# Head loop of a streaming encoder step: the low halves of the streamed weights are made by VectorE, one step behind each evacuation, and none of them there by GpSimd

## The chip, the core and the metric

The kernel runs on one core of a Trainium2 chip. The metric is the device time of one execution in microseconds (us); lower is better. TensorE (PE in the rows) multiplies, VectorE (DVE), ScalarE (ACT) and GpSimd (POOL) do elementwise work, and SyncE (SP) issues most of the DMAs. PEld is TensorE's weight load, which overlaps its matmuls.

## What is computed

One layer over 544 frames (512 of a new stream, 32 of a running one), all in float32, with a model width of 2048:

```
h = rms_norm(x);  z = h @ w_in          # w_in 2048 x 9216, as 72 units of 128 columns
conv branch : GLU -> causal depthwise conv, width 31 -> LayerNorm -> swish -> w_conv_out
attn branch : q, k: rms_norm and rotary; (softmax1 - lambda * softmax2) @ v; rms_norm -> w_attn_out
x = x + (sigmoid(gate_c) * conv + sigmoid(gate_a) * attn) @ w_out
x = x + peer(rms_norm(x))               # product-key retrieval over 16384 single-neuron experts
```

## The kernel before

The weights stream through SBUF as 368 **units** of 128x2048 float32 (1 MB each), in two slots. A product keeps float32 accuracy by splitting both operands into a high half in the short fp32r type and a low half that holds the rest: `w_hi` is a copy of `w_raw` by ScalarE (L752), `w_lo` is `w_raw - w_hi`, and TensorE adds three products per tile: high by high, high by low, low by high. So unit n can start when `lo_ready` has counted its low half. Its high half can be made when TensorE is done with unit n-2, whose slot it takes, and the load of unit n+2 is issued by SyncE when the low half of unit n is made.

The **head loop** (the first 72 units, 9 for each of 8 heads, two heads in one round of the loop, "even" and "odd") computes `z` and everything of attention and convolution. For step i = 0 to 8 of a head TensorE runs the unit's product (L1682; 96 matmuls) and, at fixed places between the blocks of the product, small pieces for the head: sums of squares for the norms (L1694, `stats`), rotations, scores (L1747), transposes of the mixed probabilities (L1763, L1766; before the last of them a tiny matmul at L1732), and products with the values (L1776). TensorE works in order, so a piece whose input is late holds the unit behind it.

VectorE also works in order, and its code in the head loop is written out by hand. Per unit it evacuates the result from PSUM to `zb` (`evac`, L1094 and L1092). In steps 0 and 1 it turns q and k (`rope`, a reciprocal at L1099 and seven short instructions); in steps 3 to 7 it works through five groups of scores, `att_max` (L1122, L1125, L1128) and `att_mix` (L1136 to L1141); from step 4 on it runs the 31 taps of the convolution (L1161, L1164, each a pass over 128x574); at the end of a head it norms the attention output (`o_norm`, L1169 to L1177). Between these pieces it makes 26 **turns** per pair of heads (L1057): a turn transposes one unit of the expert table from `u_in` to `u_out`. Both have two buffers: SyncE stores `u_out` to DRAM in four DMAs (`u_rows`) after each turn, and turn t has to wait until the store of turn t-2 has landed.

GpSimd makes the low half of a unit in four quarters of 128x512 (`lo`, L687): all those of the head loop and part of the later ones, 147 units in all; units 0 and 1 are made ahead of the loop. Later in the program VectorE makes low halves too, whole, with `split` (L1050).

Of the kernel before, what the change touches and what calls it, by code (L numbers as in the profile page):

```python
# [45 lines left out]
NZ, NA, NC_, NO, NQ, NU, NV = 72, 8, 8, 16, 8, 128, 128  # L46
U_ATT = NZ
U_OUT = NZ + NA + NC_
U_PQ = U_OUT + NO
U_PU = U_PQ + NQ  # L50
U_PV = U_PU + NU
UNITS = U_PV + NV
ZPH = 9
# [26 lines left out]
TOPK_UNITS = 8  # L80
# [33 lines left out]
def build(nc, w_all, x_t, consts, late, params, lams, keys_t, past_k, past_v, hist,  # L114
          y_t, k_t, v_n, cst_p, cst_s):
    ctx = ExitStack()
    with ctx:
# [236 lines left out]
        def slot(j):  # L354

            return j if j < SLOTS else (j - SLOTS + SA) % SLOTS
# [316 lines left out]
        @block.gpsimd  # L673
        def _(pool):
            pool.memset(u[:, 0:HIST], 0.0).then_inc(u_zeroed, 1)

            def lo_whole(w, slot):
                pool.wait_ge(hi_ready, w + 1)
                pool.tensor_tensor(w_lo[:, slot, :], raw[:, slot, :], w_hi[:, slot, :].bitcast(F32), ALU.subtract)\  # L679
                    .then_inc(lo_ready, 1)  # L680

            def lo(w, slot, nth):

                pool.wait_ge(hi_ready, w + 1)
                for q in range(4):
                    cols = slice(q * UNITW // 4, (q + 1) * UNITW // 4)
                    ins = pool.tensor_tensor(w_lo[:, slot, cols], raw[:, slot, cols], w_hi[:, slot, cols].bitcast(F32), ALU.subtract)  # L687
                    if q < 3:
                        ins.then_inc(lo_part, 1)
                    else:  # L690
                        pool.wait_ge(lo_part, nth)
                        ins.then_inc(lo_ready, 1)

            for k in range(1, KD, 2):
                pool.wait_ge(x_loaded[k // 4], 16)
                pool.tensor_tensor(xsq[:, k, :], xs[:, k, :], xs[:, k, :], ALU.mult).then_inc(xsq_pool, 1)
                if k == KD // 2 - 1:
                    lo_whole(0, 0)
            lo_whole(1, 1)
            made = 0  # L700
            for w0, w1 in ((2, U_PQ + 2), (U_PQ + 3, U_PU + TOPK_UNITS - 1), *((U_PU + TOPK_UNITS * t, U_PU + TOPK_UNITS * (t + 1) - 1)
                                                                   for t in range(1, TT)), (U_PU + TOPK_UNITS * TT, U_PU + U_G0 + 1)):
                pool.wait_ge(lo_ready, w0)
                w = w0
                if w % 2:
                    lo(w, 1, 3 * made + 3)
                    w, made = w + 1, made + 1
                pairs = (w1 - w) // 2
                if pairs:
                    with pool.Fori(0, pairs) as v:  # L710
                        for n in range(2):
                            lo(v * 2 + (n + w), n, v * 6 + 3 * (made + n + 1))
                w, made = w + 2 * pairs, made + 2 * pairs
                if w < w1:
                    lo(w, 0, 3 * made + 3)
                    made += 1

            def fetch(j):

                if j >= NG:  # L720
                    pool.wait_ge(row_taken, j - NG + 1)
                table = u_rows.rearrange("c b i q n -> (c b i) (q n)") if j < SLOTS else v_rows.rearrange("g c p d -> (g c p) d")
                pool.indirect_dma_start(rows[j % NG][:, :], None, table,  # L723
                                        bass.IndirectOffsetOnAxis(v_idx[:, slot(j):slot(j) + 1], 0))\
                    .then_inc(row_loaded[j % NG], 16)

            pool.wait_ge(idx_ready, 1 + BG)
            for s in u_stored:
                pool.wait_ge(s, 64 * NKEY // 2 + 1)
            pool.wait_ge(scores_taken, TT)  # L730
            pool.wait_ge(chosen, TT)
            for j in range(SLOTS):
                if j == 2:
                    pool.wait_ge(h2g_ready, 1)
                fetch(j)
            pool.wait_ge(rows_stored, 16 * NV)
            for j in range(SLOTS, 2 * SLOTS):
                fetch(j)
# [276 lines left out]
        def _(dve):  # L1015
# [31 lines left out]
            def split(un, slot):  # L1047
                dve.wait_ge(hi_ready, un + 1)
                dve.wait_ge(lo_ready, un)
                V.tensor_tensor(w_lo[:, slot, :], raw[:, slot, :], w_hi[:, slot, :].bitcast(F32), ALU.subtract)\  # L1050
                    .then_inc(lo_ready, 1)

            def turn(hp, i):

                dve.wait_ge(u_loaded[i % 2], hp * (8 * UZ) + 16 * (i // 2 + 1))
                dve.wait_ge(u_stored[i % 2], hp * (32 * UZ) + (64 * (i // 2) + 1))
                V.transpose(u_out[:, i % 2, :].rearrange("p (b k j) -> p k b j", b=4, k=KD), u_in[:, i % 2, :])\  # L1057
                    .then_inc(u_turned, 1)
# [72 lines left out]
            def att_mix(g, i):  # L1131

                pr = TS if i == QT else P
                keys = PAST + TS if i == QT else (i + 1) * P
                dve.wait_ge(exp_done, g + 2)
                own.by(V.reciprocal(sm[0:pr, S_RC:S_RC + 2], sm[0:pr, S_SUM:S_SUM + 2]))  # L1136
                settle()
                own.by(V.tensor_scalar(e[0:pr, 0, 0:keys], e[0:pr, 0, 0:keys], sm[0:pr, S_RC:S_RC + 1], None, ALU.mult))
                own.by(V.tensor_tensor(sm[0:pr, S_C1:S_C1 + 1], sm[0:pr, S_RC + 1:S_RC + 2], sm[0:pr, S_NLAM:S_NLAM + 1], ALU.mult))
                settle()  # L1140
                V.scalar_tensor_tensor(e[0:pr, 0, 0:keys], e[0:pr, 1, 0:keys], sm[0:pr, S_C1:S_C1 + 1],  # L1141
                                       e[0:pr, 0, 0:keys], ALU.mult, ALU.add).then_inc(a_ready, 1)
# [10 lines left out]
            def taps(h, lo_, hi_):  # L1153

                for w in range(lo_, hi_):
                    cw = par[:, bass.ds(h * TAPS + (P_CW + w), 1)]
                    src = u[:, w:w + TP + HIST + TS]
                    if w == 0:
                        dve.wait_ge(glu_ready, h + 1)
                        dve.wait_ge(c_stored, h * 32 + 1)  # L1160
                        own.by(V.tensor_scalar(c_run[:, :], src, cw, par[:, bass.ds(h + P_CB, 1)], ALU.mult, ALU.add))  # L1161
                    else:
                        settle()
                        ins = V.scalar_tensor_tensor(c_run[:, :], src, cw, c_run[:, :], ALU.mult, ALU.add)  # L1164
                        (own.by(ins) if w < TAPS - 1 else ins.then_inc(conv_done, 1))
# [15 lines left out]
            with dve.Fori(0, NH // 2) as hp:  # L1181
                own.loop(hp, 2 * per_head)
                turns = iter(range(UZ))
                for r in range(2):
                    h = hp * 2 + r
                    g = h * STEPS
                    for i in range(3):
                        turn(hp, next(turns))
                        evac(hp, r, i)
                        turn(hp, next(turns))  # L1190
                        if i < 2:
                            rope(h, i)
                    for s in range(2):
                        att_max(g + s, s)
                        if s > 0:
                            turn(hp, next(turns))
                        att_mix(g + s, s)
                        if s == 0:
                            turn(hp, next(turns))
                        evac(hp, r, s + 3)  # L1200
                    glu(h, (r + 4) % 2)
                    taps(h, 0, 2)
                    for s in range(2, STEPS):
                        w = 2 + 8 * (s - 2)
                        att_max(g + s, s)
                        turn(hp, next(turns))
                        taps(h, w, w + 2)
                        att_mix(g + s, s)
                        taps(h, w + 2, w + 6)
                        if r == 1 and s > 2:  # L1210
                            turn(hp, next(turns))
                        evac(hp, r, s + 3)
                        taps(h, w + 6, w + 8)
                    if r == 0:
                        turn(hp, next(turns))
                    taps(h, 2 + 8 * (STEPS - 2), TAPS)
                    evac(hp, r, 8)
                    o_norm(h)
                    if r == 0:
                        turn(hp, next(turns))  # L1220
            own.endloop(NH // 2)
# [90 lines left out]
            for ct in range(NO):  # L1312
                v, n = ct // 2, ct % 2
# [218 lines left out]
            i = 0  # L1532
# [605 lines left out]
```

## Time and profile before

| | us |
|---|---|
| three timed runs | 3839.36, 3843.67, 3845.42 (median 3843.67) |
| the profiled execution: its time / its span | 3842.24 / 3840.4 |
| the head loop in it | 41 to 1055 of the span |

The profiled execution is 1.4 us below the median, and 1.8 us of its time lie outside its span. Its granted TensorE clock was 0.995 of full speed on average. Times in the rows below count from the start of the span.

### The profile page before, as it was taken

The page shows a single profiled execution, that of the slowest core. Times are in us where ns is not written, and L with a number is a line of the kernel's source. Part 1 is how long each engine was busy: PE and PEld are TensorE (multiplying, and loading weights), DVE is VectorE, ACT ScalarE, POOL GpSimd, SP SyncE. Part 2 cuts the span into 40 slices and gives each one's busy share as a digit, 9 for nine tenths or more (in the row PEclk, how much of TensorE's full clock was granted, in tenths as well). Part 3 has the DMA queues.
Part 4 walks back from the last instruction along what each step waited for, and adds up shares of the span by engine and source line. Part 5 has one row for each costly group of instructions (what it writes and reads, how often), then busy time and mean ns, then how long its engine had stood idle before and what let it go on. Part 6 is the DMA issues. An engine that isn't in the chain of part 4 may idle for free.

```text
span 3840.4 us, 66332 instructions
## 1 busy us (share of the span) xinstructions
PE 3761.9 (98%) x24875; PEld 3712.1 (97%) x24875; DVE 3016.4 (79%) x3615; ACT 1102.3 (29%) x1120; POOL 1267.1 (33%) x923
## 2 busy tenths in 40 slices
PE   8999999999999998999999999999999999999999
PEld 7999999999999998999999999999999999999999
DVE  6887788778865544688789999997588888888876
ACT  3333333332321112232233333332222222222221
POOL 3443344334444442455532222223022222222220
PEclk9999999999999999999999999999999999999999
DMA  7899898998889988999989999999889989898995
GB/s 271 287 332 328 311 305 305 334 324 285 308 303 303 355 327 301 377 375 365 373 332 387 386 380 387 382 385 387 293 314 352 360 319 359 324 343 339 340 362 191
DMA packets 451705, 1285.55 MB, mean 335 GB/s; under 512 B 34368, under 2 KB 258368, under 8 KB 343360
## 3 DMA queue, kind: packets, MB, share of 16 engines
q1 hardware_dynamic: 372576, 876.99, 64.0%
q0 software_dynamic: 46080, 335.56, 22.3%
q10 hardware_dynamic: 32832, 70.07, 4.7%
q8 instruction: 140, 2.29, 0.2%
q14 instruction: 77, 0.63, 0.0%
HBM read 1070.18 MB, written 345.75 MB: 369 GB/s over the span
## 4 chain that ended last, share of the span: by engine, by line
PE 52%; issue 27%; POOL 14%; DMA 4%; DVE 2%; ACT 1%; SPq 0%; POOLq 0%; ACTq 0%; DVEq 0%
PE ST L2019 24%; PE ST L1942 18%; POOL w_lo L687 13%; PE PA L1942 4%; PE PA L1682 3%; PE ST L1995 2%; DMA w_raw<-w_all 2%; DVE w_lo L1050 1%; DMA rows<-u_rows,v_idx 1%; DMA rows<-v_rows,v_idx 1%; PE PA L1923 1%; ACT w_hi L752 1%; DMA u_rows<-u_out 1%; DVE PA L1578 0%; POOL w_lo L679 0%
## 5 line engine op out<-in xcount | busy, mean ns | idle before, releaser
L687 POOL TENSOR_TENSOR w_lo<-w_raw,w_hi 128x512 fp32r<-128x512 f32 x588 | 817.3, 1422 | 1093.0 <-ACT w_hi L752 1055.5
L752 ACT ACTIVATE w_hi<-w_raw 128x2048 fp32r<-128x2048 f32 x368 | 704.0, 1913 | 1314.5 <-PE ST L2019 595.4
L2019 PE MATMUL ST<-wt_hi,w_hi 128*128 128x384 f32 x2048 | 684.9, 334 | 3.0 <-DVE w_lo L1050 3.0
L2019 PE MATMUL ST<-wt_hi,w_lo 128*128 128x384 f32 x2048 | 684.1, 334 | 0.0
L2019 PE MATMUL ST<-wt_lo,w_hi 128*128 128x384 f32 x2048 | 684.1, 334 | 0.0
L1050 DVE TENSOR_TENSOR w_lo<-w_raw,w_hi 128x2048 fp32r<-128x2048 f32 x219 | 500.9, 2287 | 166.2 <-ACT w_hi L752 156.9
L1682 PE MATMUL PA<-h_hi,w_hi 128*128 128x272 f32 x2496 | 536.2, 296 | 4.7 <-DVE w_lo L1050 4.3
L1682 PE MATMUL PA<-h_hi,w_lo 128*128 128x272 f32 x2496 | 517.7, 289 | 0.0
L1682 PE MATMUL PA<-h_lo,w_hi 128*128 128x272 f32 x2496 | 516.0, 288 | 0.0
L1942 PE MATMUL ST<-h_hi,w_hi 128*128 128x384 f32 x1408 | 509.2, 362 | 3.5 <-DVE w_lo L1050 3.5
L723 POOL DMA_INDIRECT rows<-v_rows,v_idx x160 | 245.3, 1533 | 801.2 <-DVE PA L1578 728.1
L1942 PE MATMUL ST<-h_hi,w_lo 128*128 128x384 f32 x1408 | 475.8, 338 | 0.0
L1942 PE MATMUL ST<-h_lo,w_hi 128*128 128x384 f32 x1408 | 474.0, 337 | 0.0
L1682 PEld LDWEIGHTS PA<-h_hi,w_hi 128*128 128x128 f32 x2496 | 394.9, 189 | 23.7 <-issue 17.6
L1682 PEld LDWEIGHTS PA<-h_lo,w_hi 128*128 128x128 f32 x2496 | 393.7, 189 | 0.0
L1682 PEld LDWEIGHTS PA<-h_hi,w_lo 128*128 128x128 f32 x2496 | 391.1, 189 | 0.0
L2019 PEld LDWEIGHTS ST<-wt_hi,w_hi 128*128 128x128 f32 x2048 | 384.4, 188 | 4.7 <-DVE w_lo L1050 4.6
L1578 DVE SCALAR_TENSOR_TENSOR PA<-rows,w_g,PA 128x2048 f32<-128x2048 f32 x158 | 371.0, 2348 | 20.6 <-DMA rows<-v_rows,v_idx 20.0
L2019 PEld LDWEIGHTS ST<-wt_lo,w_hi 128*128 128x128 f32 x2048 | 384.4, 188 | 0.0
L2019 PEld LDWEIGHTS ST<-wt_hi,w_lo 128*128 128x128 f32 x2048 | 384.4, 188 | 0.0
L723 POOL DMA_INDIRECT rows<-u_rows,v_idx x160 | 183.0, 1144 | 584.0 <-DVE rows L1491 577.0
L1057 DVE STREAM_TRANSPOSE u_out<-u_in 128x2048 f32<-128x2048 f32 x104 | 239.2, 2303 | 105.2 <-DMA u_rows<-u_out 93.8
(275 smaller groups left out, 6123.4 us busy)
## 6 DMA issues: line engine op xcount, KB each, us to landing
w_raw<-w_all SPq DMA_DIRECT2D x368, 1024.0 KB
u_in<-w_all SPq DMA_DIRECT2D x128, 1024.0 KB, 8.6
u_rows<-u_out SPq DMA_DIRECT2D x512, 256.0 KB, 7.6
v_rows<-w_all SPq DMA_DIRECT2D x128, 1024.0 KB, 11.1
a_scr<-gb ACTq DMA_DIRECT2D x128, 192.0 KB, 6.5
g_scr<-g_st ACTq DMA_DIRECT2D x24, 1024.0 KB
gl_st<-g_scr SPq DMA_DIRECT2D x30, 768.0 KB
a_st<-a_scr SPq DMA_DIRECT2D x30, 768.0 KB
```

The lines of the kernel that those rows point to most:

```text
L687: ins = pool.tensor_tensor(w_lo[:, slot, cols], raw[:, slot, cols], w_hi[:, slot, cols].bitcast(F32), ALU.subtract)
L723: pool.indirect_dma_start(rows[j % NG][:, :], None, table, bass.IndirectOffsetOnAxis(v_idx[:, slot(j):slot(j) + 1], 0))\
L752: act.activation(w_hi[:, slot, :], raw[:, slot, :], ACT.Copy).then_inc(hi_ready, 1)
L1050: V.tensor_tensor(w_lo[:, slot, :], raw[:, slot, :], w_hi[:, slot, :].bitcast(F32), ALU.subtract)\
L1057: V.transpose(u_out[:, i % 2, :].rearrange("p (b k j) -> p k b j", b=4, k=KD), u_in[:, i % 2, :])\
L1578: V.scalar_tensor_tensor(acc_g, rows[j % NG][:, :], w_g[:, bass.ds(col, 1)], acc_g, ALU.mult, ALU.add)\
L1682: last = mm(out[:, f, :], a, rhs, start=(x == 0 and y == 0), stop=(x == n - 1 and y == 2))
L1923: last = mm(PV[n][:, f, :], a, b[:, k, f * HT:(f + 1) * HT], start=(k == 0 and y == 0), stop=(k == KD - 1 and y == 2))
L1942: last = mm(dst[n], a, b[:, k, 0:NT], start=(k == 0 and y == 0), stop=(k == KD - 1 and y == 2))
L1995: last = mm(out, oh2[:, sl, :], oh1[:, sl, :], start=True, stop=True)
L2019: last = mm(PB[n % 2][:, k, :], a, r_[b][:, c, :], start=(c == 0 and y == 0), stop=(c == GRP - 1 and y == 2))
```

## The change

The first range of units that GpSimd works through starts at 74 (`NZ + 2`) where it started at 2, so GpSimd makes none of the units 2 to 73. VectorE makes these 72 low halves with `split`, nine per head, at places written into its code: the low half of the unit two steps ahead, behind the evacuation of step i and some of the work that follows it. What `split` needs is that the high half is there (`hi_ready`) and that the low half before it is counted (`lo_ready`).

```
-            for w0, w1 in ((2, U_PQ + 2), (U_PQ + 3, U_PU + TOPK_UNITS - 1), ...
+            for w0, w1 in ((NZ + 2, U_PQ + 2), (U_PQ + 3, U_PU + TOPK_UNITS - 1), ...
                 pool.wait_ge(lo_ready, w0)
...
+            def split_next(hp, r, i):
+                n = r * ZPH + i + 2
+                split(hp * (2 * ZPH) + n, n % 2)
...
                         turn(hp, next(turns))
                         evac(hp, r, i)
                         turn(hp, next(turns))
+                        split_next(hp, r, i)
                         if i < 2:
                             rope(h, i)
                     for s in range(2):
                         att_max(g + s, s)
                         if s > 0:
                             turn(hp, next(turns))
+                            split_next(hp, r, 3)
                         att_mix(g + s, s)
...
                         w = 2 + 8 * (s - 2)
                         att_max(g + s, s)
                         turn(hp, next(turns))
+                        split_next(hp, r, s + 2)
                         taps(h, w, w + 2)
                         att_mix(g + s, s)
...
                     if r == 0:
                         turn(hp, next(turns))
+                    split_next(hp, r, 7)
                     taps(h, 2 + 8 * (STEPS - 2), TAPS)
                     evac(hp, r, 8)
                     o_norm(h)
+                    split_next(hp, r, 8)
                     if r == 0:
                         turn(hp, next(turns))
```

The first place is on VectorE where an even head ends and the odd one begins: the last instruction of `o_norm` (writing `o_lo_st`), two turns, the evacuation of step 0, a third turn, the start of `rope`. Before:

```order
L1177 SCALAR_TENSOR_TENSOR o_lo_st<-oraw,small,o_hi 128x544
L1055 REGISTER_ALU
L1056 REGISTER_ALU
L1057 STREAM_TRANSPOSE u_out<-u_in 128x16x4x32 x2
L1074 REGISTER_ALU
L1076 ISA
L1094 TENSOR_TENSOR zb<-PA,rs_77 128x544
L1055 REGISTER_ALU
L1056 REGISTER_ALU
L1057 STREAM_TRANSPOSE u_out<-u_in 128x16x4x32
L1098 ISA
L1099 RECIPROCAL rstd<-rstd 128x544
```

Now, from behind `o_lo_st` on (line numbers behind L1052 are 4 higher):

```order
L1048 REGISTER_ALU
L1050 TENSOR_TENSOR w_lo<-w_raw,w_hi 128x2048
L1059 REGISTER_ALU
L1060 REGISTER_ALU
L1061 STREAM_TRANSPOSE u_out<-u_in 128x16x4x32 x2
L1080 ISA
L1098 TENSOR_TENSOR zb<-PA,rs_77 128x544
L1059 REGISTER_ALU
L1060 REGISTER_ALU
L1061 STREAM_TRANSPOSE u_out<-u_in 128x16x4x32
L1048 REGISTER_ALU
L1050 TENSOR_TENSOR w_lo<-w_raw,w_hi 128x2048
```

One low half now stands between `o_norm` and the two turns, and one between the third turn and `rope`.

The second place is on VectorE in the middle of a head (the fourth group of scores, s = 3): the end of `att_max`, a turn, the next taps of the convolution. Before:

```order
L1125 TENSOR_REDUCE small<-ST 128x2
L1021 REGISTER_ALU
L1128 TENSOR_SCALAR small<-small 128x2
L1055 REGISTER_ALU
L1056 REGISTER_ALU
L1057 STREAM_TRANSPOSE u_out<-u_in 128x16x4x32
L1164 ISA
L1164 SCALAR_TENSOR_TENSOR c_run<-u,params_sb,c_run 128x574
```

Now:

```order
L1129 TENSOR_REDUCE small<-ST 128x2
L1021 REGISTER_ALU
L1132 TENSOR_SCALAR small<-small 128x2
L1059 REGISTER_ALU
L1060 REGISTER_ALU
L1061 STREAM_TRANSPOSE u_out<-u_in 128x16x4x32
L1048 REGISTER_ALU
L1050 TENSOR_TENSOR w_lo<-w_raw,w_hi 128x2048
L1168 ISA
L1168 SCALAR_TENSOR_TENSOR c_run<-u,params_sb,c_run 128x574
```

The low half stands behind the turn, ahead of the taps and of the `att_mix` that follows them; it stands so in the groups s = 2, 3 and 4.

## Rows read from the trace of the kernel before

**Rows 1.** The page: the span, and busy time, share, instructions of each engine

```profile
span 3840.4 us, 66332 instructions
PE 3761.9 (98%) x24875; PEld 3712.1 (97%) x24875; DVE 3016.4 (79%) x3615; ACT 1102.3 (29%) x1120; POOL 1267.1 (33%) x923
```

**Rows 2.** Busy time by stretch, the head loop: from:to, length, engines, clock, DMA

```profile
41.00:1055.00 1014.00, 998.85 (x7738) 968.25 (x7737) 812.87 (x875) 320.32 (x475) 400.50 (x288) 1.00 0.89 313
```

**Rows 3.** Waits in the head loop: who <- for whom: us, times, longest

```profile
DVE u_out L1057 <- DMA u_rows<-u_out: 93.8, 37, 7.7
...
PE ST L1694 <- ACT sq L791: 6.3, 4, 1.9
...
PE ST L1732 <- DVE e L1141: 4.5, 4, 1.1
...
PE ST L1763 <- DVE e L1141: 4.1, 4, 1.4
```

**Rows 4.** Groups of the head loop: count, busy us, mean ns, idle before

```profile
L687 POOL TENSOR_TENSOR w_lo<-w_raw,w_hi 128x512 fp32r<-128x512 f32 x288 | 400.5, 1423 | 616.2 <-ACT w_hi L752 616.2
...
L1164 DVE SCALAR_TENSOR_TENSOR c_run<-u,params_sb,c_run 128x574 f32<-128x574 f32 x240 | 238.3, 993 | 23.9 <-DVE c_run L1161 1.3
...
L1128 DVE TENSOR_SCALAR small<-small 128x2 f32<-128x2 f32 (+1 forms) x40 | 27.8, 696 | 1.4
```

**Rows 5.** The page's groups: VectorE's own low halves, later in the program

```profile
L1050 DVE TENSOR_TENSOR w_lo<-w_raw,w_hi 128x2048 fp32r<-128x2048 f32 x219 | 500.9, 2287 | 166.2 <-ACT w_hi L752 156.9
```

**Rows 6.** VectorE in order of time: step 8's evacuation, three heads running [idle before]

```profile
542.15 0.72 DVE L1094 TENSOR_TENSOR zb<-PA,rs 128x544 f32<-128x544 f32 x1 [0.32 <-PE PA L1682]
...
665.01 0.72 DVE L1094 TENSOR_TENSOR zb<-PA,rs 128x544 f32<-128x544 f32 x1 [0.88 <-PE PA L1682]
...
793.02 0.72 DVE L1094 TENSOR_TENSOR zb<-PA,rs 128x544 f32<-128x544 f32 x1 [0.36 <-PE PA L1682]
```

**Rows 7.** TensorE in order of time: three waits of odd heads, an even head's place

```profile
470.57 0.33 PE L1763 MATMUL ST<-consts_sb,e 128*128 128x128 f32 x1 [1.43 <-DVE e L1141]
...
650.40 0.28 PE L1732 MATMUL ST<-consts_sb 128*128 128x2 f32 x2
...
698.77 1.29 PE L1694 MATMUL ST<-sq,consts_sb 128*128 128x272 f32 x4 [1.91 <-ACT sq L791]
...
778.27 0.38 PE L1732 MATMUL ST<-consts_sb 128*128 128x2 f32 x2 [1.14 <-DVE e L1141]
```

**Rows 8.** Busy time by stretch, behind the wait at 698.77: PEclk is 0.53

```profile
699.50:702.80 3.30, 3.30 (x15) 3.16 (x15) 2.75 (x2) 2.26 (x2) 1.56 (x2) 0.53 1.02 406
```

**Rows 9.** VectorE from an even head's end into the odd head

```profile
670.36 1.31 DVE L1175 TENSOR_SCALAR o_hi<-oraw,small 128x544 f32 x1
671.71 1.69 DVE L1177 SCALAR_TENSOR_TENSOR o_lo_st<-oraw,small,o_hi 128x544 fp32r<-128x544 f32 x1
673.32 4.49 DVE L1057 STREAM_TRANSPOSE u_out<-u_in 128x2048 f32<-128x2048 f32 x2
...
686.11 2.31 DVE L1057 STREAM_TRANSPOSE u_out<-u_in 128x2048 f32<-128x2048 f32 x1 [7.69 <-DMA u_rows<-u_out]
688.34 3.51 DVE L1099 RECIPROCAL rstd<-rstd 128x544 f32<-128x544 f32 x1
```

**Rows 10.** ScalarE, the high half in step 1 of that head

```profile
699.27 1.89 ACT L752 ACTIVATE w_hi<-w_raw 128x2048 fp32r<-128x2048 f32 x1
```

**Rows 11.** VectorE in the second half of that head

```profile
738.30 1.81 DVE L1164 SCALAR_TENSOR_TENSOR c_run<-u,params_sb,c_run 128x574 f32<-128x574 f32 x1 [0.17 <-DVE c_run L1161]
...
744.67 1.74 DVE L1164 SCALAR_TENSOR_TENSOR c_run<-u,params_sb,c_run 128x574 f32<-128x574 f32 x2
...
761.33 0.49 DVE L1138 TENSOR_SCALAR e<-e,small 128x512 f32<-128x512 f32 x1
...
772.99 0.16 DVE L1128 TENSOR_SCALAR small<-small 32x2 f32<-32x2 f32 x1
```

**Rows 12.** TensorE behind the head loop, the third unit of the merge

```profile
1073.40 0.82 PE L1682 MATMUL PA<-o_hi,w_hi 128*128 128x272 f32 x2 [3.56 <-POOL w_lo L687]
```

More of the change, by code:

```diff
@@ L700, in _ @@
             made = 0
-            for w0, w1 in ((2, U_PQ + 2), (U_PQ + 3, U_PU + TOPK_UNITS - 1), *((U_PU + TOPK_UNITS * t, U_PU + TOPK_UNITS * (t + 1) - 1)
+            for w0, w1 in ((NZ + 2, U_PQ + 2), (U_PQ + 3, U_PU + TOPK_UNITS - 1), *((U_PU + TOPK_UNITS * t, U_PU + TOPK_UNITS * (t + 1) - 1)
                                                                    for t in range(1, TT)), (U_PU + TOPK_UNITS * TT, U_PU + U_G0 + 1)):
@@ L1051, in split, with split_next @@
                     .then_inc(lo_ready, 1)
+            def split_next(hp, r, i):
+                n = r * ZPH + i + 2
+                split(hp * (2 * ZPH) + n, n % 2)
             def turn(hp, i):
@@ L1190, in _ @@
                         turn(hp, next(turns))
+                        split_next(hp, r, i)
                         if i < 2:
@@ L1196, in _ @@
                             turn(hp, next(turns))
+                            split_next(hp, r, 3)
                         att_mix(g + s, s)
@@ L1206, in _ @@
                         turn(hp, next(turns))
+                        split_next(hp, r, s + 2)
                         taps(h, w, w + 2)
@@ L1215, in _ @@
                         turn(hp, next(turns))
+                    split_next(hp, r, 7)
                     taps(h, 2 + 8 * (STEPS - 2), TAPS)
@@ L1218, in _ @@
                     o_norm(h)
+                    split_next(hp, r, 8)
                     if r == 0:
```

## The prediction, on record before the run

> **What bounds the kernel now.** The page comes first: TensorE is busy in 98% of the span, VectorE in 79%, GpSimd in 33% [rows 1]. The change acts on the head loop alone, so the second view is the busy time of that stretch: of 1014.0 us TensorE is busy 998.9, VectorE 812.9, ScalarE 320.3, GpSimd 400.5 [rows 2]. GpSimd is not what anybody waits for: its 288 quarters take 400.5 us there, and in front of them it sat 616.2 us waiting for ScalarE's high halves [rows 4]. So taking the work from GpSimd shortens no path by itself; what can be won or lost is TensorE's waiting.
>
> How much waiting there is, the length of a head tells. Step 8's evacuation starts each time just behind TensorE: 542.15, 665.01, 793.02 [rows 6]. An even head takes 665.01 - 542.15 = 122.9 us, an odd head 128.0. The reader should see that the same matmuls run in both, so an odd head loses 5.1 us; four of them, 20.5 us, which is about all that can be won. The list of waits names where: on the squares of `zb` (L1694, 6.3 us in 4 waits), on the mix of the first score group (L1763, 4.1 in 4) and on the mix of the last (L1732, 4.5 in 4) [rows 3]. All three are VectorE being late: the squares wait for its evacuation of step 1, the other two for its `att_mix`. VectorE itself loses 93.8 us to the landing of its stores of the expert table [rows 3]; the longest of these waits, 7.69 us at 686.11, is at the head of an odd head, where two turns run back to back at 673.32 and the third needs the first one's store landed [rows 9]. The odd heads are thus already bound by VectorE at three places, the even heads by TensorE.
>
> **The change, part by part.**
>
> *Work moved.* 72 low halves come to VectorE, 9 per head. The nearest row is the same instruction later in the program: 2287 ns, 219 times [rows 5]. 72 x 2.29 = 165 us, 20.6 us per head.
>
> *Work that gets shorter.* VectorE's instructions run longer beside GpSimd's subtraction. Two taps take 1.74 us, 0.87 each, where GpSimd is idle; a single one that meets it takes 1.81 [rows 11]. The mean of all 240 is 993 ns [rows 4], so 0.12 x 30 = 3.7 us per head come back. The small scaling in `att_max` is 0.16 us alone [rows 11] and 696 ns on average, 5 per head [rows 4]: 2.7 us. In `o_norm` GpSimd always runs, so no row shows its last two instructions, 1.31 and 1.69 [rows 9], without it. They can at best fall to what a similar scaling (0.49) and a tap (0.87) take [rows 11], a saving of 1.6 us, at worst save nothing. I take 1.6, because both stand far above rows of their own size. Together some 8 us per head.
>
> The Trainium skill, SBUF — State Buffer, section "SBUF: two separate sides", says why: VectorE with two SBUF inputs and a GpSimd instruction that reads SBUF share one read interface, and the later one is blocked until the other has finished. The direction agrees with the rows; the size is less, since a tap loses 0.94 us at 738.30 while a GpSimd quarter takes 1.42. If each of 36 quarters per head held VectorE back for its full 1.42 us, 51 us per head would come back and VectorE would end lighter than before; I go by the rows.
>
> *VectorE's total.* 812.9 + 165 - 8 x 8 = 914 of 1014 us, 90%. It is not full, so the sum has to be made at the places where TensorE waits.
>
> *Start of an odd head.* One low half stands between `o_norm` and the two turns. `o_norm` ends 1.6 us earlier, so the turns are 2.29 - 1.6 = 0.7 us late, their store too, and the third turn starts at 686.8 instead of 686.11. Behind it stands the next low half, so the reciprocal of `rope` (688.34 [rows 9]) comes 0.7 + 2.29 = 3.0 us later, and with it everything up to the evacuation of step 1, the squares, and TensorE's wait at 698.77, which grows from 1.91 to about 4.9 us (part of it already as a wait for the low half itself, which is made at 691.3, about when its unit is due). Four odd heads: +12.0. With nothing saved in `o_norm` it would be 4.6 per head.
>
> *First mix.* TensorE waits there today in four places, 4.1 us in all [rows 3]. The low half of step 1 also waits for ScalarE, whose high half in that step starts at 699.27, behind the evacuation [rows 10], and runs 1.89; so does that of step 2. But TensorE arrives 3 us later itself, and the waits of `att_mix` for a GpSimd quarter are gone. I let these two cancel and drop the old wait: -4.1.
>
> *Second half of an odd head.* From the first tap to the last mix VectorE has no pause. Three low halves go in, 6.9 us. The taps and scalings give back 6.4, but the 0.9 of the first tap is of no use, since the scores behind it are not there yet. Late by 6.9 - 5.5 = 1.4 us, on top of today's 1.14 at 778.27 [rows 7]. Four: +5.6.
>
> *Even heads.* At the same place TensorE had no wait at 650.40 [rows 7], so there is next to no slack. Of the same 1.4 I take 0.7 (between 0 and 1.4): +2.8. At their start no two turns are back to back, and VectorE waits for stores and for ScalarE there; I count the low halves as covered by these waits. Without that cover the rope would be late by 2.29 twice, 4.6 us per head.
>
> *Clock.* Behind the 1.91 us at 698.77 the granted clock was 0.53 for 3.3 us [rows 8], half of which is lost: 1.7 us. The other waits of rows 7 show no such drop behind them. With waits of 4.9 us I expect one in every odd head, three more than today (+5.1), and behind the last mix in every second one (+3.4).
>
> *Behind the loop.* TensorE's 3.56 us for a low half at 1073.40 [rows 12] hang on the last head's `o_norm`, whose store stands ahead of that unit's load in SyncE's queue. It ends 1.6 earlier: -1.6. The two low halves of units 72 and 73 that VectorE makes in the loop come before TensorE needs them.
>
> Sum: 12.0 - 4.1 + 5.6 + 2.8 + 5.1 + 3.4 - 1.6 = +23.2. On the profiled execution's own 3842.2 us that gives 3865.4; I say **3865 us**. Measured from the median of the runs, 1.4 higher, the step is 21 us, 0.6%; 0.2% (7.7 us) is about what a measurement of this kernel tells from no change.
>
> **The rivals.**
>
> *Hidden (no change).* VectorE has 100 us free in the stretch even after the change, and each low half might fall into its waits for stores. For it: 93.8 us of such waits [rows 3]. Against it: the places. The low half at the odd head's start stands behind the wait of 7.69 us, not in it. If SyncE's stores landed sooner for being less crowded, the 12.0 and the clock's 5.1 would go, and the old wait with its 4.1 would stay: 3842.2 + 5.6 + 2.8 + 3.4 - 1.6 = 3852, or 3842.2 - 1.6 = 3841 if the second half too is covered. The Trainium skill's Perfetto Trace Analysis, "Identifying the Most-Contended Engine", would have it so: improve the engine with the highest occupancy, which VectorE at 90% still is not. Chance 0.20.
>
> *Faster.* VectorE ends lighter than before: the relief per head exceeds the 20.6 us moved in. The place is every tap, scaling and `o_norm` instruction that met GpSimd; my rows give 8 us, and 20.6 is the point from which it decides. Then the odd heads fall to the even heads' length: 3842.2 - 20.5 - 1.6 = 3820, half of that 3831. For it stands only that no row of the head loop shows these instructions with GpSimd idle throughout. Chance 0.11.
>
> *VectorE bound throughout.* If `o_norm` gains nothing (4.6 instead of 3.0 per odd head, +6.4), the even heads' starts are not covered (+4.6 in half of them, +9) and every long wait costs the clock twice as long (another +8.5), the time is 3865 + 24 = 3889. For it: the back-to-back turns, and a chain of stores that leaves 0 to 2 us between landing and use. Chance 0.13.
>
> **How the numbers follow.** The forecast has 0.56 and its own range is 3852 to 3880. The other three have 0.20, 0.11, 0.13. The range 3838 to 3888 leaves out most of the faster case and half of the bound one, less than 2 in 10. Slower by over 0.2%: 0.56 + 0.13, less a little of the forecast's low end, plus the hidden rival's upper end: 0.69. Same 0.20, faster 0.11.
>
> **What would show it.** In the changed kernel's profile: no GpSimd subtraction between 58 and 1050 us, 72 more low halves of 2.29 us on VectorE, taps at 0.87 throughout; even heads of 123 to 124 us, odd heads of 132 to 134; TensorE's wait for the squares in odd heads at 4 to 5 us with the granted clock at half behind it; its wait for the last mix at 2.5. I am wrong if the odd heads are at 128 or below, if VectorE's taps are longer than 0.87 without GpSimd, or if TensorE's waits name the low halves rather than squares and mixes.

## The result, and the profile after

| | before | after |
|---|---|---|
| median of six runs each, us | 3839.45 (3836.4 to 3845.42) | 3864.18 (3857.22 to 3868.1) |
| ratio, with its 95% interval | | 1.0059 [1.0049, 1.0068] |
| the profiled execution: time / span, us | 3842.24 / 3840.4 | 3866.59 / 3864.8 |

The change makes the kernel slower by 0.6%, three times the 0.2% that the prediction called measurable. Between the two profiled executions the step is 24.4 us; 23.2 were forecast.

The page of the kernel after, span and engines, which answers to [rows 1]:

```profile
span 3864.8 us, 65976 instructions
PE 3770.4 (98%) x24875; PEld 3720.1 (96%) x24875; DVE 3076.9 (80%) x3687; ACT 1101.2 (28%) x1120; POOL 863.6 (22%) x635
```

GpSimd has 288 instructions and 403.5 us fewer, VectorE has 72 instructions and 60.5 us more. Already here the reader should stop: 72 low halves of 2.29 us are 165 us, so more than 100 us have gone from VectorE's other instructions in the whole program. By shares alone VectorE is still far from its limit.

The busy time of the head loop after, from its start to the last head's step 8, and of its last seven heads alone; then the same seven heads of before (columns as in [rows 2]):

```profile
41.00:1069.68 1028.68, 999.89 (x7646) 968.12 (x7645) 868.72 (x941) 315.62 (x472) 0.00 (x0) 0.99 0.88 306
165.75:1069.68 903.93, 876.98 (x6694) 849.13 (x6693) 766.63 (x828) 277.95 (x413) 0.00 (x0) 0.98 0.88 307
```

```profile
163.90:1043.50 879.60, 864.66 (x6694) 837.78 (x6694) 710.51 (x764) 278.17 (x413) 349.80 (x252) 1.00 0.89 315
```

The same 6694 matmuls take 903.9 instead of 879.6 us. These 24.3 us are as much as the two executions differ by in all: the first head is 1.9 us longer and the program behind the loop 1.8 us shorter. GpSimd's busy time there is zero, as it should be. VectorE goes from 710.5 to 766.6, up by 56.1. The next view, groups of VectorE's instructions in these seven heads, says how this comes about:

```profile
L1168 DVE SCALAR_TENSOR_TENSOR c_run<-u,params_sb,c_run 128x574 f32<-128x574 f32 x211 | 171.8, 814 | 20.6 <-DVE c_run L1165 1.2
L1050 DVE TENSOR_TENSOR w_lo<-w_raw,w_hi 128x2048 fp32r<-128x2048 f32 x63 | 142.5, 2262 | 8.1 <-ACT w_hi L752 8.1
L1132 DVE TENSOR_SCALAR small<-small 128x2 f32<-128x2 f32 (+1 forms) x35 | 5.9, 167 | 1.2
```

63 low halves add 142.5 us, so 142.5 - 56.1 = 86.4 us came back: 12.3 us per head, where I had priced 8. A tap takes 814 ns instead of 993, the small scaling 167 instead of 696 [rows 4].

The length of a head, read as in [rows 6] from step 8's evacuation on VectorE, three heads running:

```profile
554.94 0.72 DVE L1098 TENSOR_TENSOR zb<-PA,rs 128x544 f32<-128x544 f32 x1 [1.40 <-PE PA L1691]
...
678.56 0.72 DVE L1098 TENSOR_TENSOR zb<-PA,rs 128x544 f32<-128x544 f32 x1
...
811.63 0.72 DVE L1098 TENSOR_TENSOR zb<-PA,rs 128x544 f32<-128x544 f32 x1 [1.40 <-PE PA L1691]
```

The even head takes 123.6 us (122.9 before), the odd one 133.1 (128.0 before). The waits of the head loop name the same places as [rows 3]:

```profile
DVE u_out L1061 <- DMA u_rows<-u_out: 70.5, 31, 7.3
...
PE ST L1703 <- ACT sq L791: 13.8, 4, 3.7
PE ST L1741 <- DVE e L1145: 13.5, 8, 3.7
...
PE ST L1772 <- DVE e L1145: 1.4, 1, 1.4
```

TensorE's wait for the squares grew from 6.3 to 13.8 us, the one for the last mix from 4.5 in four places to 13.5 in eight, and the one for the first mix shrank from 4.1 to 1.4. No line names a low half. VectorE's own waiting for stores fell from 93.8 to 70.5 us: that fits a part of the low halves lying in it, but not at these places. On TensorE, the waits of the odd head that starts at 678.56, the even head's place just ahead of it, and the clock behind both odd waits (0.54 and 0.53 in the column PEclk):

```profile
663.79 0.38 PE L1741 MATMUL ST<-consts_sb 128*128 128x2 f32 x2 [0.38 <-DVE e L1145]
...
713.89 2.06 PE L1703 MATMUL ST<-sq,consts_sb 128*128 128x272 f32 x4 [3.48 <-ACT sq L791]
...
795.38 0.38 PE L1741 MATMUL ST<-consts_sb 128*128 128x2 f32 x2 [3.05 <-DVE e L1145]
```

```profile
713.80:717.20 3.40, 3.31 (x11) 2.85 (x12) 3.04 (x2) 3.07 (x4) 0.00 (x0) 0.54 1.05 308
795.75:799.10 3.35, 3.35 (x18) 3.30 (x18) 2.92 (x5) 2.09 (x3) 0.00 (x0) 0.53 0.92 299
```

The four-matmul row at 713.89 lasts 2.06 us where [rows 7] has 1.29: half clock can be seen in the length of a matmul. By the clock records of the traces there are such drops at both places in all four odd heads, seven of 3.41 us and one of 6.83; in before the loop had one of 3.41.

VectorE at the end of the even head, which answers to [rows 9]:

```profile
683.64 0.50 DVE L1179 TENSOR_SCALAR o_hi<-oraw,small 128x544 f32 x1
684.18 0.79 DVE L1181 SCALAR_TENSOR_TENSOR o_lo_st<-oraw,small,o_hi 128x544 fp32r<-128x544 f32 x1
684.88 2.29 DVE L1050 TENSOR_TENSOR w_lo<-w_raw,w_hi 128x2048 fp32r<-128x2048 f32 x1
687.08 4.50 DVE L1061 STREAM_TRANSPOSE u_out<-u_in 128x2048 f32<-128x2048 f32 x2
...
699.34 2.31 DVE L1061 STREAM_TRANSPOSE u_out<-u_in 128x2048 f32<-128x2048 f32 x1 [7.15 <-DMA u_rows<-u_out]
701.58 2.25 DVE L1050 TENSOR_TENSOR w_lo<-w_raw,w_hi 128x2048 fp32r<-128x2048 f32 x1
703.75 3.54 DVE L1103 RECIPROCAL rstd<-rstd 128x544 f32<-128x544 f32 x1
```

and further on in that head, ahead of its last mix:

```profile
788.08 2.31 DVE L1061 STREAM_TRANSPOSE u_out<-u_in 128x2048 f32<-128x2048 f32 x1 [0.46 <-DMA u_rows<-u_out]
790.32 2.25 DVE L1050 TENSOR_TENSOR w_lo<-w_raw,w_hi 128x2048 fp32r<-128x2048 f32 x1
792.49 1.77 DVE L1168 SCALAR_TENSOR_TENSOR c_run<-u,params_sb,c_run 128x574 f32<-128x574 f32 x2
...
794.82 0.51 DVE L1145 SCALAR_TENSOR_TENSOR e<-e,small 32x288 f32<-32x288 f32 x1
```

TensorE's row at 795.38 starts as soon as this mix is done. Turn, low half and two taps, 6.3 us, stand between the scores and a mix of 0.51 us.

### The profile page after: what moved, and what is told of

Same layout as the page of the kernel before. It is cut to its first block, busy times and chain, and to the rows that moved or that the text cites. A ratio compares the mean times of both kernels' runs of the same rounds, so it can differ in the third digit from the quotient of the medians.

```text
span 3864.8 us, 65976 instructions
## 1 busy us (share of the span) xinstructions
PE 3770.4 (98%) x24875; PEld 3720.1 (96%) x24875; DVE 3076.9 (80%) x3687; ACT 1101.2 (28%) x1120; POOL 863.6 (22%) x635
## 3 DMA queue, kind: packets, MB, share of 16 engines
q8 instruction: 140, 2.29, 0.2%
## 4 chain that ended last, share of the span: by engine, by line
PE 67%; issue 13%; DVE 9%; POOL 5%; DMA 4%; SPq 1%; ACT 1%; DVEq 0%; POOLq 0%; ACTq 0%
PE ST L2028 25%; PE ST L1951 19%; PE PA L1691 14%; POOL w_lo L687 5%; PE PA L1951 4%; DVE w_lo L1050 3%; DVE c_run L1168 2%; PE ST L2004 2%; DMA u_rows<-u_out 2%; DMA rows<-v_rows,v_idx 1%; DVE u_out L1061 1%; PE ST L1703 1%; SPq L403 1%; PE PA L1932 1%; DVE small L1129 1%
## 5 line engine op out<-in xcount | busy, mean ns | idle before, releaser
L1050 DVE TENSOR_TENSOR w_lo<-w_raw,w_hi 128x2048 fp32r<-128x2048 f32 x291 | 664.1, 2282 | 177.5 <-ACT w_hi L752 168.9
L687 POOL TENSOR_TENSOR w_lo<-w_raw,w_hi 128x512 fp32r<-128x512 f32 x300 | 416.2, 1418 | 1522.3 <-ACT w_hi L752 1485.5
L1061 DVE STREAM_TRANSPOSE u_out<-u_in 128x2048 f32<-128x2048 f32 x104 | 239.6, 2307 | 75.5 <-DMA u_rows<-u_out 70.5
```

## The experiments

My theory: the low halves cost where they stand. Those in front of the squares of an odd head and of the last mix make TensorE wait, and the clock with it; the others lie in slack. The rivals: that the new order of the waits on `lo_ready` costs, not VectorE's time; and that VectorE's load counts as a whole, each low half as much as the next. In the short diffs below a minus is a line of the parent kernel. Every ratio is against before, in the same job; its medians there were 3838.91, 3839.03 and 3838.48 us.

**1. The relief alone.** Before, GpSimd's quarters of the head loop cut to 8 columns.

```
-    cols = slice(q * UNITW // 4, (q + 1) * UNITW // 4)
+    cols = slice(q * UNITW // 4, q * UNITW // 4 + 8)    # units 2 to 73
```

> The kernel before, with GpSimd's subtraction in the head loop cut from 512 to 8 columns per quarter (so the low halves of units 2 to 73 are mostly left out); VectorE makes none there. It shows what VectorE gains when GpSimd leaves it alone, with no work added. My theory (place by place): VectorE gets back about 8 us per head, TensorE's waits in the odd heads for the squares (6.3 us in all), the first mix (4.1) and the last mix (4.5) nearly go, with one clock drop (1.7) and 1.6 behind the loop: about 3822 us, 3818 to 3828. Rival, the sharing costs VectorE nothing that matters: 3836 to 3842.

Measured: 3818.99 us, ratio 0.9948 [0.9934, 0.9962]. The busy time of the head loop up to the last head's step 8, in that kernel and in before:

```profile
41.00:1029.48 988.48, 983.23 (x7639) 953.81 (x7638) 715.34 (x870) 313.18 (x471) 62.23 (x284) 1.00 0.90 318
```

```profile
41.00:1043.50 1002.50, 987.56 (x7650) 957.17 (x7649) 804.80 (x870) 316.47 (x472) 394.78 (x284) 1.00 0.89 314
```

For the same 870 instructions VectorE takes 715.3 us instead of 804.8. By the medians, what GpSimd's subtractions take from VectorE is worth 20 us. Of the 19.1 us between these two executions 14.0 lie in this stretch, where TensorE's idle time falls from 14.9 to 5.3 us; the rest lies behind the loop, where the edit changes nothing and where the traces of this document differ by up to 10 us from one another. The thin quarters also make each low half earlier, but no wait of TensorE in the loop of before names a low half. So the change takes these 20 us away first, and its low halves then cost about 45.

**2. The order and the waits alone.** After, VectorE's low halves cut to 32 of 2048 columns, with every wait and signal kept.

```
-    V.tensor_tensor(w_lo[:, slot, :], raw[:, slot, :], ...)
+    V.tensor_tensor(w_lo[:, slot, 0:32], raw[:, slot, 0:32], ...)    # units 2 to 73
```

> The changed kernel with VectorE's low halves in the head loop cut from 2048 to 32 columns (most of the low halves of units 2 to 73 left out); places, waits and counts are those of the changed kernel. My theory: the loss is the 2.29 us each that the subtraction takes at its place, so without them the time is that of the thin GpSimd kernel, 3820 to 3829 us. Rival, the order and its waits cost it (low halves that come later than GpSimd's did, VectorE held up by the waits for ScalarE's high halves, later loads): 3855 to 3865.

Measured: 3819.62 us, ratio 0.9955 [0.9941, 0.9968]. The median is that of experiment 1, so the first rival is out: the new waits cost nothing that shows, the 2.26 us do.

**3 and 4. One late place at a time.** Nothing is left out here. In experiment 3 step 8's low half moves between the two turns at an even head's end, and step 0's ahead of the third turn of an odd head. In experiment 4 the turn of the last score group moves behind that group's mix.

```
+    if r == 1 and i == 0:                   # 3
+        split_next(hp, r, i)
     turn(hp, next(turns))
-    split_next(hp, r, i)
+    if r == 0 or i > 0:
+        split_next(hp, r, i)
...
     o_norm(h)
-    split_next(hp, r, 8)
     if r == 0:
         turn(hp, next(turns))
+    split_next(hp, r, 8)
```

```
     att_max(g + s, s)                       # 4
-    turn(hp, next(turns))
+    if s < STEPS - 1:
+        turn(hp, next(turns))
...
     att_mix(g + s, s)
+    if s == STEPS - 1:
+        turn(hp, next(turns))
```

> The changed kernel with two low halves moved at the start of an odd head alone: the one ahead of the two back-to-back turns goes between them, the one behind the third turn goes ahead of it, into VectorE's 7 us wait for the landing store. Same work, same count. My theory (place): TensorE's wait for the squares in the odd heads, 13.8 us in 4, nearly goes and with it four clock drops of 1.7; some of it comes back at the first mix (up to 4): 3843 to 3850 us against some 3864. Rival, VectorE's total work binds: 3862 to 3866. Rival, the low halves' lateness binds: the one of the third turn comes 4 us earlier, but no wait names it, so no change either.

> The changed kernel with the turn of the last score group moved behind that group's mix, in every head; low halves stay where they are. My theory (place): the last mix ends 2.3 to 2.7 us earlier, so TensorE's wait there falls from 3.2 to about 0.7 in odd heads and from 0.95 to 0 in even ones, and the four clock drops behind it (1.5 each) go: 3844 to 3850 us. Rival, total work of VectorE binds: 3862 to 3866. Rival, the turn's store then lands later and the next turns give it back: 3858 to 3864.

Measured: 3854.08 us, ratio 1.0046 [1.0033, 1.0060], and 3853.59 us, ratio 1.0043 [1.0029, 1.0057]. Each gives back about 10 us, less than the 14 to 21 and 14 to 20 I expected. The waits in the head loop, experiment 3 and then 4:

```profile
PE ST L1744 <- DVE e L1145: 12.2, 8, 2.7
PE ST L1759 <- DVE kn_t L1119: 5.2, 4, 1.4
PE ST L1775 <- DVE e L1145: 4.1, 5, 1.2
```

```profile
PE ST L1706 <- ACT sq L791: 14.9, 4, 3.7
PE ST L1744 <- DVE e L1145: 1.6, 4, 0.4
PE PA L1694 <- DVE w_lo L1050: 1.6, 2, 1.3
```

Each move empties its own place: no squares wait in 3, 1.6 us instead of 13.5 ahead of the last mix in 4. But 3 hands part of the lateness on to the scores (L1759, 5.2 us) and the first mix (L1775, 4.1). I had left out that what is moved away from one late place stands in front of the next. In 4, whose trace is of an execution 7 us above its median, the squares wait is 1.1 us longer than in after and TensorE waits 1.6 us for a low half (L1694). That the moved turn does this is not shown: experiments 6 and 7 below leave the turn where it was, and TensorE waits 0.6 and 0.9 us for a low half there too.

**5 to 7. Whose low halves cost.** After, with the low halves of some steps cut to 32 columns, the edit of experiment 2 with a condition:

```
-    split(hp * (2 * ZPH) + n, n % 2)
+    split(hp * (2 * ZPH) + n, n % 2, 32 if i in (8, 0, 1, 2) else UNITW)    # 5; 6: (4, 5, 6); 7: (3, 7)
```

> The changed kernel with the low halves of steps 8, 0, 1 and 2 (36 of 72, those around a head's start) cut to 32 columns, so mostly left out; the other 36 whole. Whole thin kernel 3820, changed kernel 3864: 44 us of work in all. Place theory: TensorE's wait for the squares (13.8) and its four clock drops (6.8) go, the wait for the last mix stays: 3840 to 3846 us. Rival, every low half costs alike: half... 4 of 9 of 44, 3844: this run alone doesn't part them, the next two do.

> The changed kernel with the low halves behind the turns of score groups 2 to 4 (24 of 72) cut to 32 columns, the others whole. Place theory: the wait for the last mix (13.5) and the clock drops behind it (6) go, the one for the squares stays: 3842 to 3848 us. Rival, every low half costs alike: 3 of 9 of 44, so 3849.

> The changed kernel with the low halves of the two places that are left, in score group 1 and ahead of the last five taps (16 of 72), cut to 32 columns, the others whole. Place theory: TensorE waits for nothing behind these two, VectorE has caught up before the next place: 3861 to 3865 us, no change. Rival, every low half costs alike (VectorE's total binds): 2 of 9 of 44, so 3854.

| | thin | us | ratio to before | gain on after, per low half |
|---|---|---|---|---|
| 5, steps 8, 0, 1, 2 | 36 | 3844.43 | 1.0017 [1.0008, 1.0026] | 19.8, 0.55 |
| 6, steps 4, 5, 6 | 24 | 3841.32 | 1.0007 [0.9998, 1.0016] | 22.9, 0.95 |
| 7, steps 3, 7 | 16 | 3861.36 | 1.0050 [1.0036, 1.0064] | 2.8, 0.18 |

The gains (3864.18 less the median, across jobs whose own medians of before lie within 1 us) add up to 45.4, and all of them thin (experiment 2) gives 44.6. The traces agree: the last seven heads are 17.0, 21.1 and 2.9 us shorter than in after, 41.0 together, and 42.1 with all thin. So the places are independent of each other, and by where it stands a low half costs from about 1 us down to 0.2, which is not clear of noise: the intervals of experiment 7 and of after overlap. Experiment 6 came out 0.7 us below the range that I expected. The second rival, the load as a whole, would have given each about 0.6 us and experiment 7 some 10. The waits of the head loop, 5, 6 and 7 in order:

```profile
PE ST L1741 <- DVE e L1145: 12.0, 8, 2.6
PE ST L1772 <- DVE e L1145: 3.9, 6, 1.0
```

```profile
PE ST L1703 <- ACT sq L791: 14.1, 4, 3.7
PE ST L1772 <- DVE e L1145: 1.4, 2, 1.2
```

```profile
PE ST L1703 <- ACT sq L791: 14.1, 4, 3.7
PE ST L1741 <- DVE e L1145: 12.2, 8, 2.8
```

Thin low halves at the start empty the squares wait and leave the last mix as it was, those in the middle do the reverse, and those of steps 3 and 7 empty nothing. In experiment 5 the last mix waits 2.60 to 2.62 us in each odd head, as in two heads of after, though no squares wait stands at a head's start: its lateness is made in its own half.

**8. Another share.** The relief comes from GpSimd's absence, the price from VectorE's low halves. This kernel is before, with only step 8's low half given to VectorE (between the two turns at an even head's end, behind `o_norm` at an odd one's); GpSimd makes the other eight of a head. Nothing is left out.

```
+    own = [n for n in range(2, 2 * ZPH + 1) if n != ZPH + 1]
+    with pool.Fori(0, NH // 2) as hp:
+        for x, n in enumerate(own):
+            if n in (2, ZPH + 2):
+                pool.wait_ge(lo_ready, hp * (2 * ZPH) + n)
+            lo(hp * (2 * ZPH) + n, n % 2, hp * (3 * len(own)) + 3 * (x + 1))
...
     o_norm(h)
     if r == 0:
         turn(hp, next(turns))
+    split_next(hp, r, 8)
```

> The kernel before, with one low half per head given to VectorE, that of step 8: between the two turns where an even head ends, behind the attention norm where an odd one ends. GpSimd makes the other eight, so it is silent during the norm. Place theory: the norm is 1.8 us shorter, the store behind it lands that much sooner, TensorE's wait for the squares in odd heads (6.3 in all) and for the first mix (4.1) nearly goes, one clock drop of 1.7 and 1.8 behind the loop too, the last mix stays: 3826 to 3832 us, faster than both kernels. Rival, what VectorE takes over costs 2.29 where it is placed: 3838 to 3843.

Measured: 3833.95 us, ratio 0.9988 [0.9979, 0.9997], above the range expected. Its waits in the head loop:

```profile
PE ST L1743 <- DVE e L1151: 5.8, 4, 1.5
PE ST L1774 <- DVE e L1151: 3.0, 5, 0.9
```

The squares wait is gone, the last mix waits 1.3 us more in total than in before, so the gain is only 5 us.

**9 and 10. Both moves, and the other share with a move.** Experiment 9 has the moves of 3 and 4 together. Experiment 10 is 8 with the turn of the last score group moved in odd heads only:

```
     att_max(g + s, s)
-    turn(hp, next(turns))
+    if r == 0 or s < STEPS - 1:
+        turn(hp, next(turns))
...
     att_mix(g + s, s)
+    if r == 1 and s == STEPS - 1:
+        turn(hp, next(turns))
```

> The kernel after with both of the moves that were tried apart: step 8's low half between the two turns at an even head's end and step 0's ahead of the third turn of an odd head (alone it gave back 10 us of the 25), and the turn of the last score group behind that group's mix (alone it gave back 11). Nothing is left out. If the lateness is only of place, the squares wait (13.8 us), the last-mix wait (13.5 us) and most of the clock's drops go together, and the time is 3840 to 3846, the two gains added or a little more. If what is moved out of the way of one wait is handed on to the next one, as each move alone handed some of it on, the second move undoes part of the first and the time is 3848 to 3854, no better than one move alone.

> The version in which VectorE makes step 8's low half and GpSimd the other eight of a head (3834 us), with the turn of the last score group moved behind that group's mix in odd heads only. Nothing is left out. In that version the TensorE wait that is left ahead of the last mix is 5.8 us in four odd heads, and one clock drop. If the order in front of a late link is what costs, the wait falls to about 1 us and the time is 3826 to 3831. If the turn's lateness is handed on to the head's end (the squares wait of the next head returns, 3 us or more in the heads that follow), the time stays at 3833 to 3838.

Measured: 3840.37 us, ratio 1.0010 [1.0001, 1.0019], and 3829.57 us, ratio 0.9982 [0.9973, 0.9991]. The waits of 9, then of 10:

```profile
PE ST L1762 <- DVE kn_t L1119: 7.3, 6, 1.8
PE ST L1778 <- DVE e L1145: 3.4, 6, 1.0
PE ST L1747 <- DVE e L1145: 1.6, 4, 0.4
PE ST L1709 <- ACT sq L791: 1.5, 4, 0.7
```

```profile
PE ST L1708 <- ACT sq L852: 4.2, 4, 1.1
PE ST L1777 <- DVE e L1151: 3.7, 4, 1.6
```

The busy time of 9, up to just behind its loop:

```profile
41.00:1050.00 1009.00, 994.24 (x7692) 961.09 (x7690) 873.13 (x946) 316.10 (x472) 0.00 (x0) 1.00 0.89 314
```

In 9 all 72 whole low halves are on VectorE. Up to the last head's step 8 VectorE is busy for 867.7 us, against 868.7 in after, and 24 of the 25 us are back. The two moves together give the sum of what each gave (10.1 and 10.6) and 3 more. No wait in the loop is above 1.8 us and the granted clock does not fall there; that the 3 us come from this is not shown, as the runs of after spread over 11 us. This is the strongest evidence for the theory, with nothing left out. It also shows the theory's limit: the other low halves do not all lie in slack. With them thin (experiment 2) the time is 3819.62, so in the better order they still cost 21 us; in the last seven heads TensorE idles for 13.9 us, against 1.1 with thin ones. What 9 gets back to is the time of before, because the relief of 20 us pays for the rest.

In 10 the last mix no longer waits, and a wait of 4.2 us has come up that none of the lists above has. It is not the one that I feared, for the squares of `zb` at the next head's start: L852 makes the squares of the attention output, `oraw`, and the four waits stand at the ends of the odd heads. ScalarE makes these squares behind its work on the evacuation of step 7, for which it waits 6.9 us in each of them, and VectorE makes that evacuation behind four taps and a turn: the lateness has gone on to the next place. The time is the lowest of the kernels that make every low half: 0.2% below before, and its interval does not reach 1.

## Why the prediction was right, and where a step missed

The time (3865, measured 3864), the lengths of the heads (123 to 124 and 132 to 134, measured 123.6 and 132.2 to 134.7) and the mechanism hold. That the time came out to 1 us is luck: two terms of the sum were mis-sized by some 5 us each, and their errors cancel; the others are off by at most 1.9. The sum also started from an execution 2.8 us above the median of the six runs of before. Of what would have shown it wrong nothing came: odd heads at 128, longer taps, waits that name low halves. Of what would show it, the wait for the squares was announced at 4 to 5 us and is 3.2 to 3.7.

- **VectorE's total** was put at 914 us; it is 868.7 up to the last head's step 8 and 877.1 up to 1080. The relief is 12.3 us per head, not 8. The taps give 5.4 us (208.5 to 171.0 us in seven heads, 210 taps each), not 3.7: I had priced them at the 0.87 us of a pair with GpSimd idle, and the mean is 0.81. The small scalings give 2.6 (2.7 forecast), `o_norm` 1.9 (1.6). What I had not priced are the small products and the scaling of `att_mix` (12.9 to 5.3 and 18.1 to 13.3 us), 1.8 per head. The break-even of the "faster" rival, 20.6, stays far off.
- **Start of an odd head**, +12.0: measured 13.8 - 6.3 = +7.5. The reciprocal of `rope` starts 703.75 - 678.56 = 25.2 us behind step 8's evacuation, 23.3 before [rows 6, 9]: 1.9 us later, where I said 3.0. The two turns are 0.2 late, not 0.7, as `o_norm` saved more; the third turn is even 0.3 early, since the wait for its store shrank from 7.69 to 7.15 us; only the low half behind it, 2.2 us, stays whole.
- **First mix**, -4.1: -2.7. The wait left the three odd heads that had it, but the first head has one of 1.4 us.
- **Last mix**, +5.6 and +2.8: +7.5 and +1.5. In odd heads it waits 2.60, 2.62, 3.05 and 3.73 us (forecast 2.5), in the four even heads 0.38 each (0.7). The sum is 9.0 for 8.4.
- **Clock**, +8.5 (5.1 and 3.4): I expected a drop behind the squares in every odd head and behind the last mix in every second one. It came at both in every one. 7 x 3.41 + 6.83 = 30.7 us at 0.5 cost 15.4; less the 1.7 of before, +13.7.
- **Behind the loop**, -1.6. TensorE's wait for the low half is 2.75 us [rows 12: 3.56], and one drop of the clock of 3.41 us behind it replaces one of 6.83: -0.8 - 1.7 = -2.5.

```profile
1098.26 0.52 PE L1691 MATMUL PA<-o_hi,w_hi 128*128 128x272 f32 x2 [2.75 <-POOL w_lo L687]
```

Measured, the sum is 7.5 - 2.7 + 9.0 + 13.7 - 2.5 = 25.0, against 24.4 between the two executions. The start of an odd head was 4.5 too dear, since `o_norm` saved more and the store's wait took up a part, and the clock 5.2 too cheap, since it fell behind every long wait: these are the two steps that missed.

The low halves were counted as covered at the start of even heads; this holds, since an even head is 0.7 us longer than before and 0.38 of that is the last mix. The time of the "hidden" rival is reached in experiment 9, in another order, but not by its mechanism: the low halves still cost 21 us there. The Trainium skill, Perfetto Trace Analysis, "Identifying the Most-Contended Engine", says to optimize the engine with the highest occupancy first. That is TensorE here, busy for 97% of the loop beside VectorE's 84%. The rival's reading of it, that load on VectorE then costs nothing, does not hold in these runs: the same load gave 3864 and 3840 us by its order alone.

VectorE's instructions do get shorter without GpSimd, and not all alike: the turn takes 2307 ns against 2303 and the reciprocal of `o_norm` 3543 against 3543, while `o_hi` falls from 1302 to 503 and `o_lo_st` from 1691 to 786 (means over seven heads). The Trainium skill, SBUF — State Buffer, section "SBUF: two separate sides", names two kinds of VectorE instruction that exclude a GpSimd instruction: those in a two-port mode and those with two SBUF inputs. The taps and `o_lo_st` are of the second kind; that the transposes and reciprocals, with one input, lose nothing agrees with it if they are in no two-port mode. The scalings have one input and lose too. Which of these run in a two-port mode no run here shows.

## What to carry to other kernels

Price a piece of work that moves onto an in-order engine by what stands behind it: find the few instructions for which another engine already waits, and put the new work behind them, not ahead. In this kernel two such moves gave back 24 of the 45 us that the low halves cost, at the same load. When one late place is cleared, read the waits again, since the lateness moves on to the next one. And count what the move takes off other instructions by a run with the old work made thin, as a mean over mixed rows prices it too low.

## What was not expected of the hardware

- GpSimd's subtractions, 400 us in the head loop, lengthen VectorE's work there by 89.5 us (804.8 against 715.3 with the quarters cut to 8 columns). Even an instruction on 128x2 elements went from 167 to 679 ns on average.
- The granted clock fell behind all eight waits of 2.6 to 3.7 us in the kernel after, to 0.5 (1.2 of 2.4 GHz) for 3.41 us (once 6.83), which costs 1.7 us on top of a wait of about 3. It isn't tied to a wait of such length alone: in experiment 6 four squares waits of 3.36 to 3.73 us had two drops near them, and in experiment 5 four last-mix waits of 2.60 to 2.62 us had three. What tells these apart stays open.
